# ConvFFN: gated products reach the down projection's buffer through device memory, four stores a step and one load per two steps

## The edit

The product goes from `P` to a new buffer in device memory, `p_s`, in four stores a step, and from there to `PB` in one load for two steps; the last two slices of a half have a load each. The wait on the first down pass is split by slice. At the end of a half the stores of the last step and the load of slice 20 stand ahead of the first four panels of down weights.

```diff
+    p_s = nc.dram_tensor("p_s", [22, 4, 32, 4, 512], BF16, kind="Internal").ap()
...
-        def turn_p(s):
-            c = s % 22
+        def p_out(s):
+            half, c = s // 22, s % 22
             q.wait_ge("v_p", 4 * s + 4)
             if c == 0:
-                q.wait_ge("d_mm", 176 * (s // 22))
-            for g in range(4):
-                for p in range(4):
-                    e.dma_start(out=PB[32 * g:32 * g + 32, c, 512 * p:512 * p + 512], in_=P[s % 2][32 * p:32 * p + 32, g, :]).then_inc(*inc(f"p_dma{s % 2}", 16))
+                p_back_over(half - 1)
+            for p in range(4):
+                e.dma_start(out=p_s[c, :, :, p, :].rearrange("g c n -> c g n"), in_=P[s % 2][32 * p:32 * p + 32, :, :]).then_inc(*inc(f"p_out{s % 2}", 16))
+
+        def p_back_over(half):
+            q.wait_ge("p_in", 160 * (half + 1))
+            q.wait_ge("p_in20", 16 * (half + 1))
+            q.wait_ge("p_in21", 16 * (half + 1))
+
+        def p_in(half, c, n, name):
+            for i in range(c, c + n):
+                s = 22 * half + i
+                q.wait_ge(f"p_out{s % 2}", 64 * (s // 2 + 1))
+            if c == 0:
+                q.wait_ge("d_mm", 176 * half)
+            e.dma_start(out=PB[:, c:c + n, :], in_=p_s[c:c + n].rearrange("k g c p n -> (g c) k (p n)")).then_inc(*inc(name, 16))
...
                 turn_u(s)
                 if c > 0:
-                    turn_p(s - 1)
+                    p_out(s - 1)
+                if c % 2 == 1 and c > 1:
+                    p_in(half, c - 3, 2, "p_in")
+            p_out(22 * half + 21)
+            p_in(half, 20, 1, "p_in20")
             for g in range(4):
                 down_panel(half, 0, g)
-            turn_p(22 * half + 21)
+            p_in(half, 21, 1, "p_in21")
...
-                q.wait_ge("p_dma0", 256 * 11 * (half + 1))
+                q.wait_ge("p_in", 160 * (half + 1))
             for c in range(22):
-                if u == 0 and c == 21:
-                    q.wait_ge("p_dma1", 256 * 11 * (half + 1))
-                elif u == 0 and c == 1:
-                    q.wait_ge("p_dma1", 256 * (11 * (half + 1) - 1))
+                if u == 0 and c >= 20:
+                    q.wait_ge(f"p_in{c}", 16 * (half + 1))
...
                         if s >= 2:
-                            q.wait_ge(f"p_dma{s % 2}", 256 * (s // 2))
+                            q.wait_ge(f"p_out{s % 2}", 64 * (s // 2))
...
             for sl in range(2):
-                q.wait_ge(f"p_dma{sl}", 256 * 11 * (half + 1))
+                q.wait_ge(f"p_out{sl}", 64 * 11 * (half + 1))
```

More of the change, by code:

```diff
@@ L1382, in build_program @@
     RGP = 4
-    need("h2_in w4 w5 w6 w7 u_pad u_mm u_act u_dve u_dma v_dg v_mm v_gelu v_p p_dma0 p_dma1 d_mm d_og d_x1 o_sum o_rms o_rcp o_out")
+    need("h2_in w4 w5 w6 w7 u_pad u_mm u_act u_dve u_dma v_dg v_mm v_gelu v_p p_out0 p_out1 p_in p_in20 p_in21 d_mm d_og d_x1 o_sum o_rms o_rcp o_out")
     al = Alloc(g_off)
```

## The computation

```python
def conv_ffn(h, rows, w_up, conv_w, conv_b, w_down):
    b, n, _ = h.shape
    u = (h @ w_up).reshape(b, rows, n // rows, 2 * D_FF)
    u = dwconv2d(u, conv_w, conv_b).reshape(b, n, 2 * D_FF)
    gate, val = jnp.split(u, 2, axis=-1)
    return (jax.nn.gelu(gate) * val) @ w_down
...
x = x + g2 * conv_ffn(modulate(x, norm2_g, sh2, sc2), rows, w_up, conv_w, conv_b, w_down)
return rms_norm(x, final_g)
```

## Baseline

| what | value |
|---|---|
| time, median of 3 runs | 2958.99 us (2718.23, 2958.99, 2962.02) |
| the profiled execution: its own time, its span | 2726.61 us, 2725.1 us |
| spans of the 8 cores in it | 2686.2 to 2725.1 us |
| mean granted TensorE clock of the cores | 0.959 to 0.966 |
| PE, DVE, ACT, POOL busy | 85%, 49%, 43%, 23% of the span |
| transfers UT<-U; PB<-P | 704 of 70.1 KB; 704 of 32.0 KB |
| chain that ended last, largest shares | SPq L1499 15%, PE L1593 11%, SPq L1508 9%, PE L1555 7% |

### One profiled run, no edit

One profiled execution on the slowest core, in us unless ns is written; L12 is line 12 of the kernel. 1 busy time (PEld: TensorE's weight loads), 2 busy tenths in 40 slices (PEclk: granted clock), 3 DMA queues, 4 the chain that ended last, 5 costly groups with the idle time before them and its releaser, 6 DMA issues.

```text
span 2725.1 us, 37078 instructions; the slowest of 8 cores (2686.2 to 2725.1 us)
## 1 busy us (share of the span) xinstructions
PE 2323.9 (85%) x11524; PEld 1087.1 (40%) x11736; DVE 1325.1 (49%) x1785; ACT 1164.4 (43%) x1951; POOL 622.8 (23%) x537
## 2 busy tenths in 40 slices
PE   0785589988898938999789999998998999999896
PEld 0442334434343414555344444443443444444342
DVE  0675758878888766777422222221442222222143
ACT  0764978888888942454412222220112222222011
POOL 0000022221211101223523333330223333333022
PEclk9997899999999969999899999999999999999998
DMA  9335299999565358888424343436863434343684
GB/s 174 135 127 168 78 180 150 165 159 141 118 120 111 93 157 291 272 268 269 139 65 104 90 105 90 105 90 213 285 205 80 105 90 105 91 104 91 204 271 146
DMA packets 297167, 405.63 MB, mean 149 GB/s; under 512 B 72048, under 2 KB 220400, under 8 KB 296720
## 3 DMA queue, kind: packets, MB, share of 16 engines
q1 hardware_dynamic: 222592, 300.40, 38.0%
q0 software_dynamic: 74384, 102.85, 21.2%
HBM read 285.23 MB, written 114.96 MB: 147 GB/s over the span
## 4 chain that ended last, share of the span: by engine, by line
SPq 25%; PE 19%; issue 3%; DMA 2%; DVE 1%; ACT 0%; POOL 0%; DVEq 0%; ACTq 0%; POOLq 0%
SPq L1499 15%; PE ps L1593 11%; SPq L1508 9%; PE ps L1555 7%; DMA UT<-U 1%; PE ps L1572 1%; SPq L1477 1%; ACT U L1619 0%; DMA rgn<-wd_s 0%; POOL out L1735 0%; SPq L33 0%; DVE DT L1670 0%; DVE U L1660 0%; DVE XR L1682 0%; ACT L1647 0%
## 5 line engine op out<-in xcount | busy, mean ns | idle before, releaser
L1555 PE MATMUL ps<-H,rgn 128*128 128x512 bf16 (+1 forms) x3435 | 648.6, 347 | 70.9 <-ACT U L1619 34.7
L1555 PEld LDWEIGHTS ps<-H,rgn 128*128 128x128 bf16 x3520 | 304.2, 99 | 431.3 <-issue 108.1
L1720 POOL TENSOR_TENSOR DG<-I,FCQ 128x2048 bf16<-128x2048 bf16 x88 | 316.8, 3621 | 676.3 <-PE ps L1572 671.8
L1660 DVE CAST U<-ps 128x512 bf16<-128x512 f32 (+1 forms) x220 | 126.0, 597 | 564.2 <-PE ps L1555 311.6
L1619 ACT ACTIVATE U<-ps 128x512 bf16<-128x512 f32 (+1 forms) x220 | 110.2, 524 | 599.9 <-PE ps L1555 310.6
L1572 PE MATMUL ps<-UT,DG 128*128 128x512 bf16 x1408 | 325.5, 389 | 12.7 <-DMA UT<-U 12.4
L1701 DVE SCALAR_TENSOR_TENSOR P<-ps,FBQ,GTG 128x512 bf16<-128x512 f32 x176 | 132.1, 751 | 221.4 <-PE ps L1572 210.5
L1572 PEld LDWEIGHTS ps<-UT,DG 128*128 128x128 bf16 x1408 | 134.5, 98 | 183.5 <-issue 21.0
L1647 ACT ACTIVATE GTG<-ps,FBQ 128x512 f32<-128x512 f32 x176 | 120.9, 687 | 192.2 <-DVE P L1701 133.6
L1593 PE MATMUL ps<-rgn,PB 128*128 128x512 bf16 x690 | 155.7, 384 | 9.4 <-DMA rgn<-wd_s 8.8
L1593 PE MATMUL ps<-wdh,PB 128*128 128x512 bf16 x688 | 153.1, 379 | 0.8
(11 more groups left out here) (175 smaller groups left out, 3323.4 us busy)
## 6 DMA issues: line engine op xcount, KB each, us to landing
UT<-U SPq DMA_DIRECT2D x704, 70.1 KB, 2.1
gate_s<-GR SPq DMA_DIRECT2D x128, 256.0 KB, 6.4
GG<-gate_s SPq DMA_DIRECT2D x64, 512.0 KB, 5.6
rgn<-wu_s SPq DMA_DIRECT2D x44, 512.0 KB, 5.0
PB<-P SPq DMA_DIRECT2D x704, 32.0 KB, 1.8
rgn<-wd_s SPq DMA_DIRECT2D x40, 512.0 KB, 6.6
wdh<-wd_s SPq DMA_DIRECT2D x40, 512.0 KB, 7.1
XA<-x SPq DMA_DIRECT2D x8, 2048.0 KB, 9.4
```

The costliest lines, as they stand in the source:

```text
L1555: ins = e.matmul(o, lhsT=w[:, kc, (c % 2) * 128:(c % 2) * 128 + 128], rhs=rhs, start=kc == 0, stop=kc == 7)
L1660: return e.tensor_copy(out=dst, in_=src)
L1720: e.tensor_tensor(out=DG[d % 3][:], in0=I32[:].unsqueeze(1).broadcast_to([128, 64, 32]), in1=FCQ[:, 2 * (s % 22) + wi, :].unsqueeze(2).bro ...
```

## Timing with the edit

New time over old: 0.9906, so faster.

The change made the kernel faster by 0.9%: the ratio to the kernel before is 0.9906, with a 95% interval of 0.9883 to 0.9930.

A forecast was written before the change was run, and what follows sets the result against it. The prediction took TensorE to be near its bound in the ConvFFN steps, held back by SyncE's queue. Up to 40 or 57 us gained, less 10 to 16 us, net 25 to 45 us, gave 2684 us from 2718.23, range 2655 to 2722 us.

The forecast's parts named there:

- 22 pairs of steps times 1.8 us is 40 us, up to 57 us: ConvFFN steps: removing TensorE's gaps ahead of up gains 40 us, or 57 us if the slower matmuls vanish too.
- The down pass starts 5 to 8 us later, 10 to 16 us in all: End of each half: down panels issued behind the last four stores delay the down pass 5 to 8 us.
- The strongest way to slower: loads of 1 MB hold up the transfers of `UT`, 2790 us: Steps: loads and extra stores delay `UT`, 3 us more per pair, about 2790 us; slower by over 2%: chance 0.07.
- Net 25 to 45 us: Whole kernel: gain in the steps less the later down passes, 25 to 45 us, about 1.3%.

## Looking back

### Why the prediction was right

The prediction said: faster by about 1.3%, 2684 us, between 2655 and 2722 us, most likely within 2% of before. The measured ratio is 0.9906 (0.9883 to 0.9930), and the runs took 2690 to 2700 us. The direction and the mechanism held, and so did the price at the ends of the halves. The gain in the steps was counted too high for most cores, and that the net still came out in the forecast range owes something to luck, as told below.

**The main cause: SyncE's queue was full, and the change emptied it.** In the kernel before, the issues of a pair of steps (64 small transfers and the up weights) took SyncE's queue 43.5 to 44.2 us in the stretch that was read, and 0.1 to 0.6 us more between the groups, while TensorE needs 42.8 us; a pair lasted 44.9 to 46.6 us. So in each second step the regrouping of `U` began up to 3 us late, the evictions of the next step waited for it, and TensorE waited for them. After the change a step takes 21.4 us, TensorE's own time. In the first half's steps 70% of the chain that ended last lay on that queue before, and 92% on TensorE's matmuls after. That the issue time was the cause, and not the transfers themselves, is shown from both sides. With the direct transfers kept and half of them merely issued by GpSimd's queue, nothing going through device memory, the kernel took 2674 to 2677 us, ratio 0.9826 (0.9792 to 0.9859). With 16 stores of 32 KB in place of four of 128 KB it kept the whole gain, ratio 0.9916. With eight extra tiny transfers a step the ratio was 0.9918, and with sixteen it was 1.0485: nothing until the queue is full, and then most of the excess in every step (140 us of 155 by the traces).

**"22 pairs of steps times 1.8 us is 40 us, up to 57 us": the term that was mis-sized.** TensorE's waits on evictions fell from a median of 40.7 us a core (31.7 to 48.4) to 12.8 us (11.5 to 19.2), so by 28 us; on core 6, the slowest before, by 33.6 us. The prediction had put the mean of two gaps of one stretch, 1.3 and 2.2 us, into every pair of steps. That stretch is of core 6, where the waits were among the longest of the eight, and there the sum was nearly right: its gaps within the steps came to 37.5 us, in 29 places of 0.3 to 2.5 us. On the other cores they were 21 to 37 us. The rest of the waits on evictions belongs to the starts of the halves and stays, up to 7.2 us in one wait.

The slower matmuls were real, but rare. Behind a wait of 2.19 us 47 matmuls took 9.22 us, with a granted clock of 0.81 over them, so partly at the lower of the two levels (1.2 and 2.4 GHz); behind 1.32 us they took 7.53 us at 1.00. The 57 us of the prediction had them in each second step. Core 6 had six such groups in its 44 steps, 1.7 us each and 10 us in all, and each of the other cores had none to four. After the change there were none within the steps. They are a good part of why core 6 was the slowest before: core 4 had the same 48.4 us of waits on evictions and two such groups, and was 10 us shorter in the ConvFFN.

**"The down pass starts 5 to 8 us later, 10 to 16 us in all": right.** TensorE's wait for the first down panels went from a median of 7.7 us to 20.0 us in the two halves, 12 us more. The stores of the last step wait for the last product, and the panels stood behind them in the same queue: at the end of the first half they were issued 3.4 us after the last conv, before the change 0.6 us ahead of its end. But the price should be counted against what the emptied queue makes possible, not against the kernel before. With the panels issued ahead of those stores the ratio went from 0.9906 to 0.9846 (0.9821 to 0.9872), some 16 us of 2723; the two intervals together leave 7 to 26 us, and in the traces the median core's ConvFFN became 20 us shorter. By the 16 us, the order gave back about a third of the gain that the change had to give. Two things make this up: the wait itself, 10.2 us in each half, and the matmuls behind it. The 64 matmuls that open the down pass took 16.31 us at a granted clock of 0.85, where the kernel with the direct transfers on two queues, without any wait there, had 13.98 us for 64 at 1.00.

**"The strongest way to slower: loads of 1 MB hold up the transfers of `UT`, 2790 us": did not happen.** The median landing time of the transfers that regroup `U` into `UT` is 2.1 us before and after. The loads landed in a median of 5.9 us, within the steps between two regroupings of `U`. The wait of conv on `UT`, two in all, went from 12.4 to 11.7 us.

**"Net 25 to 45 us": right at its lower end, and in part by luck.** The ratio gives 0.0094 x 2723 = 26 us. On the median core the ConvFFN lost 18.6 us, less than the range, and on the slowest 36.4 us (1354.4 against the slowest after, 1318.0). In the ConvFFN the spread between the cores shrank from 32 to 6 us; the waits on evictions differed by 17 us from core to core before and by 8 us after. The metric is the slowest core, so it gains more than the median one. The prediction named no such effect: it had read its gaps from the slowest core, and so came to the right size for the metric without saying why.

What stays open: why single issues of SyncE's queue take 1.0 to 2.0 us in place of 0.59. They stand in the kernels with a full queue and in those with an idle one. No run here was made for it. Open, too, is what decides whether the matmuls behind a wait run slow. These are two waits of core 6 in the kernel before:

```profile
1495.13 7.53 PE L1555 MATMUL ps<-H,rgn 128*128 128x512 bf16 x47 [2.35 <-ACT U L1619]
...
1813.63 9.22 PE L1555 MATMUL ps<-H,rgn 128*128 128x512 bf16 x47 [1.96 <-ACT U L1619]
```

The longer wait left them at full speed, so the length of the wait alone doesn't tell.

### What to carry to other kernels

Add up what one queue issues in a period, at the time that the trace shows for an issue, and set it beside the busy time of the bounding engine in the same period. Under it, fewer or larger transfers bring nothing; over it, about the whole excess is paid in every period, and any way out serves: fewer issues, cheaper ones, or another engine's queue. A gain read from one core's trace is that core's: look at the waits of all of them before you multiply. When a queue has been emptied, look next at what stands in it behind a wait that comes late, here weights behind the stores of a last result. Its place in the order can be worth as much as the issues saved.

### What the runs showed of the hardware

- The time that SyncE's queue needs to issue a transfer goes little by bytes and much by kind. In these traces an issue from 32 partitions to 32 partitions took a median of 0.58 to 0.60 us, with 2.2 KB, 1 KB or 32 bytes in a partition alike. A store from partitions to device memory took 0.44 us at 128 KB and 0.42 us at 32 KB, and a load of 1 MB of product from device memory 0.38 us. The loads of 512 KB of weights took 0.32 us for down and 0.58 us for up, so the kind isn't only a matter of direction.
- A store of 128 KB to device memory landed in 2.3 us and one of 32 KB in 1.6 us; a direct transfer of 32 KB from partitions to partitions took 1.8 us. The Trainium skill, page "DMA: Bandwidth & Descriptors", section "Rules for kernel authors", advises to merge small transfers, since below 64 KB one pays mostly overhead. The landing times agree with that (four times the bytes for 1.4 times the time), but the run with 16 small stores shows that this overhead cost the kernel nothing.
- Twice the extra issues did not cost twice as much: eight a step cost nothing that can be measured, sixteen cost 140 us in the profiled spans and 158 us by the ratios.
- Waits of TensorE of 1.2 to 1.5 us left the matmuls behind them at full speed, at a granted clock of 1.00 where it was read. Around 2 us both happened in one half of one core: behind 1.96, 2.01, 2.19 and 2.25 us 47 matmuls took 9.22 us at a granted clock of 0.81, the lower level for part of them, and behind 2.35 us they took 7.53 us at 1.00. Behind the wait of 10.2 us ahead of the down pass the clock was 0.85 over 16 us.
